# Experts' loop over pairs: the down projection of the expert before, moved ahead of the up projection

## What was changed

The loop over pairs gets another order on TensorE: the down of expert i - 1 stands ahead of the up of expert i, and likewise for the even expert; scatter and transposes come behind the up. The first part of the next pair's gather stands inside the odd up, between its second and third quarter, the second part behind the scatter. VectorE takes y_out, with the choice of the bias row ahead of it, before the activation; ScalarE copies the first part of the gather before the sigmoid. The number of instructions is the same. SyncE's list and its waits stay as they are, as do `first_up` and `last_expert`. MIDDLE is only a name moved.

```diff
--- before.py
+++ after.py
@@ -1334,6 +1334,7 @@
     numbers = const(M, "slots", ROUNDS, P)
     U, BA, BT, BY, BG = psum[:, 4 * N:6 * N], 4, 5, 6, 7
     PAIRS = E // 2
+    MIDDLE = PAIRS // 2
 
     jobs = Jobs([n for n in range(BANKS - 1) if n != mixed["last_bank"]])
     for t in range(T):
@@ -1535,8 +1536,8 @@
                     flag.append(second_flag(act))
                 with act.Fori(0, PAIRS - 1) as p:
                     i = i0 + p * 2 + 1
+                    gather_out(r * PAIRS + p + 1, 0)
                     sigmoid(i)
-                    gather_out(r * PAIRS + p + 1, 0)
                     aT_out(i)
                     gather_out(r * PAIRS + p + 1, 1)
                     sigmoid(i + 1)
@@ -1652,17 +1653,17 @@
                     gate(r, e)
                     dve.wait_ge(gathered, (r * PAIRS + p + 1) * 2)
                     choose(r, p + 1)
-                    activate(i)
-
                     dve.wait_ge(down_used, (i - 1) * DOWN + 1)
                     choose_own(e + 1, 0)
                     y_out(i - 1)
+                    activate(i)
+
                     gatedT_out(i, 1)
                     gate(r, e + 1)
-                    activate(i + 1)
                     dve.wait_ge(down_used, i * DOWN + 1)
                     choose_own(e + 2, 1)
                     y_out(i)
+                    activate(i + 1)
                 i = i0 + E - 1
                 gatedT_out(i - 1, 0)
                 gate(r, E - 1)
@@ -1746,7 +1747,7 @@
                         last = nc.tensor.matmul(gathered_bank(part, first_of_all)[:, P * k:P * k + P], hn[:, t, at:at + 2 * P - 1:2], pick[:, t].rearrange("p j s -> p (j s)"), start=t == 0, stop=t == T - 1)
                 last.then_inc(gathered, 1)
 
-            def up(i, pairs, j):
+            def up(i, pairs, j, ahead=None):
                 pe.wait_ge(bias_ready, 1)
                 pe.wait_ge(own_ready, i + 1)
                 for n in range(2):
@@ -1754,6 +1755,8 @@
                 for k in range(KC):
                     if j == 0 and k % 4 == 0:
                         pe.wait_ge(xg_ready, pairs * 2 + k // 4 + 1)
+                    if ahead is not None and k == KC // 2:
+                        gather(ahead, 0)
                     if k % 2 == 0:
                         pe.wait_ge(up_here[k // 2], (i + 1) * 16)
                     for n in range(2):
@@ -1823,17 +1826,16 @@
                 with pe.Fori(begin, end) as p:
                     i = r * E + p * 2 + 1
                     emptied(i - 1)
-                    up(i, r * PAIRS + p, 1)
                     down(i - 1, 0, r * PAIRS + p)
-                    gather(r * PAIRS + p + 1, 0)
+                    up(i, r * PAIRS + p, 1, r * PAIRS + p + 1)
+                    scatter(i - 1, 0)
+                    gather(r * PAIRS + p + 1, 1)
                     transposes(i)
-                    gather(r * PAIRS + p + 1, 1)
-                    scatter(i - 1, 0)
                     emptied(i)
+                    down(i, 1, r * (PAIRS - 1) + p)
                     up(i + 1, r * PAIRS + p + 1, 0)
-                    down(i, 1, r * (PAIRS - 1) + p)
+                    scatter(i, 1)
                     transposes(i + 1)
-                    scatter(i, 1)
 
             def last_expert(r):
                 i = r * E + E - 1
@@ -1847,12 +1849,11 @@
                 keep_busy(nc, M, bank[BG], 2)
                 last_scatter(i)
 
-            middle = PAIRS // 2
             first_up(0)
             flag = second_flag(pe)
-            pairs_of(0, 0, middle)
+            pairs_of(0, 0, MIDDLE)
             with pe.If(flag == 1):
-                pairs_of(0, middle, PAIRS - 1)
+                pairs_of(0, MIDDLE, PAIRS - 1)
                 last_expert(0)
                 with pe.Fori(1, ROUNDS) as r:
                     first_up(r)
```

## What the kernel has to compute

```python
logits = (xf @ w_router + b_router)                 # 256 tokens, 32 experts
top_val, top_idx = lax.top_k(logits, 4)
gates = softmax(top_val)
...
u = xb @ w1[e] + b1[e]                              # up: 1024 -> 2048
glu = minimum(u[:, ::2], 7.0)
lin = clip(u[:, 1::2], -7.0, 7.0)
a = glu * sigmoid(1.702 * glu) * (lin + 1.0)
yb = a @ w2[e] + b2[e]                              # down: 1024 -> 1024
...
y = zeros.at[row_tok].add(yb * row_gate[:, None])   # back to the tokens, weighed
```

## The kernel as it stood

| | us |
|---|---|
| median of three runs | 1884.37 |
| lowest and highest | 1883.65, 1886.13 |
| the profiled execution | 1885.89 |
| its span, first to last instruction | 1884.1 |
| mean granted TensorE clock in it | 0.995 |

### One profiled run, no edit

How to read it: one execution, slowest core, us unless ns; L and a number is a source line. 1 busy time by engine, 2 the same in 40 slices (tenths; PEclk the granted TensorE clock), 3 DMA queues, 4 the chain that set the end, 5 groups by cost and what they waited for, 6 DMA issues and landing times.

```text
span 1884.1 us, 24288 instructions
## 1 busy us (share of the span) xinstructions
PE 1804.4 (96%) x9788; PEld 1142.0 (61%) x9788; DVE 773.6 (41%) x1150; ACT 571.7 (30%) x911; POOL 16.6 (1%) x33
## 2 busy tenths in 40 slices
PE   7999999999999999989999999999999999999998
PEld 4799888743333333333333333336988888978886
DVE  3867655511112111121111211215676666666665
ACT  4444554410101100010100110005555545645552
POOL 0000001000000000000000000000000000000000
PEclk9999999999999999999999999999999999999999
DMA  9976755899999999999999999999455556336552
GB/s 344 334 249 230 241 198 189 298 409 426 430 430 431 430 430 431 431 429 430 430 430 432 430 429 431 431 429 347 141 179 190 191 199 204 114 111 203 196 172 100
DMA packets 155690, 592.39 MB, mean 314 GB/s; under 512 B 6735, under 2 KB 85775, under 8 KB 129120
## 3 DMA queue, kind: packets, MB, share of 16 engines
q1 hardware_dynamic: 153104, 582.90, 78.6%
q0 software_dynamic: 2512, 8.45, 1.5%
HBM read 590.26 MB, written 1.07 MB: 314 GB/s over the span
## 4 chain that ended last, share of the span: by engine, by line
PE 79%; DMA 15%; DVE 3%; ACT 2%; issue 1%; SPq 0%; DVEq 0%; ACTq 0%
PE psum L1762 18%; DMA expert_ring<-in_w_mlp_dram 13%; PE psum L426 9%; PE psum L1780 8%; PE psum L392 7%; PE psum L394 7%; PE psum L393 7%; PE psum L425 4%; PE psum L1746 4%; PE psum L410 2%; PE psum L1800 2%; PE psum L411 2%; PE psum L412 2%; ACT expert_arena L1516 1%; DMA base<-in_w_ada_dram 1%
## 5 line engine op out<-in xcount | busy, mean ns | idle before, releaser
L1762 PE MATMUL psum<-shared,expert_arena 128*64 128x512 f32 x1536 | 342.2, 597 | 18.3 <-DMA shared<-in_w_mlp_dram 18.3
L1615 DVE TENSOR_SCALAR expert_arena<-psum 128x512 f32<-128x512 f32 x32 | 22.1, 692 | 582.9 <-PE psum L1762 582.9
L1762 PEld LDWEIGHTS psum<-shared,expert_arena 128*64 128x64 f32 x1536 | 106.1, 137 | 238.3 <-issue 202.5
L426 PE MATMUL psum<-layer_x_parts,layer_w_hi 128*128 128x512 f32 x704 | 240.5, 396 | 0.4 <-DVE layer_x_parts L2112 0.4
L1522 ACT ACTIVATE expert_arena<-expert_arena 128x512 f32<-128x512 f32 x32 | 20.2, 630 | 561.7 <-DVE expert_arena L1615 561.7
L425 PE MATMUL psum<-layer_x_parts,layer_w_lo 128*128 128x256 f32 x616 | 171.8, 279 | 0.0
L353 DVE TENSOR_TENSOR mixer_w_lo<-mixer_ring,mixer_w_hi 128x1024 fp32r<-128x1024 f32 x96 | 116.3, 1222 | 88.3 <-ACT mixer_w_hi L348 87.8
L353 DVE TENSOR_TENSOR layer_w_lo<-slots_ahead,layer_w_hi 128x1024 fp32r<-128x1024 f32 x96 | 116.8, 1224 | 85.4 <-ACT layer_w_hi L348 85.4
L348 ACT CAST mixer_w_hi<-mixer_ring 128x1024 fp32r<-128x1024 f32 x96 | 100.0, 1048 | 151.9 <-PE psum L394 80.4
L426 PEld LDWEIGHTS psum<-layer_x_parts,layer_w_hi 128*128 128x128 f32 x704 | 125.8, 188 | 24.6 <-DVE layer_x_parts L2112 0.8
L392 PE MATMUL psum<-layer_w_hi,layer_x_parts 128*128 128x512 f32 (+1 forms) x368 | 134.2, 365 | 1.0 <-DVE layer_x_parts L2112 1.0
(11 more groups left out here) (321 smaller groups left out, 2641.9 us busy)
## 6 DMA issues: line engine op xcount, KB each, us to landing
shared<-in_w_mlp_dram SPq DMA_DIRECT2D x98, 2048.0 KB, 22.0
expert_ring<-in_w_mlp_dram SPq DMA_DIRECT2D x64, 2048.0 KB, 25.2
mixer_ring<-in_w_in_dram SPq DMA_DIRECT2D x38, 1024.0 KB, 5.8
slots_ahead<-in_w_mlp_dram SPq DMA_DIRECT2D x15, 2048.0 KB, 25.7
mixer_ring<-in_w_ada_dram SPq DMA_DIRECT2D x22, 1024.0 KB, 5.6
slots_ahead<-in_w_ffn_in_dram SPq DMA_DIRECT2D x22, 1024.0 KB, 5.0
memory_kv<-in_w_mlp_dram SPq DMA_DIRECT2D x15, 1024.0 KB, 24.7
kept<-in_w_mlp_dram SPq DMA_DIRECT2D x15, 1024.0 KB, 26.7
```

What stands on the lines that cost most here:

```text
L426: last = self.nc.tensor.matmul(out, hi, both[:, k].rearrange("p h s -> p (h s)"), start=k == 0, stop=k == KC - 1)
L1762: last = nc.tensor.matmul(U[CAP * h:CAP * h + CAP, N * n:N * n + N], xg[:, k, j, :], expert_slot(M, k // 2)[:, at:at + N], start=False, st ...
```

## Measured

Change in run time: +0.39%.

The median went from 1884.37 us (1883.65 to 1888.5, five runs) to **1892.61 us** (1891.85 to 1895.62, five runs), a ratio of 1.0039 [1.0028, 1.005]: slower by 8.2 us by the medians, by 5.3 to 9.4 by the interval. The prediction was 1891.1, slower. The profiled execution took 1893.33 us, its span 1891.5, its mean granted clock 0.990 (0.995 before).

What follows compares the result with a forecast made beforehand. The prediction took the full weight-load stream (about 430 GB/s, 58.49 us a pair) as the bound: +7.65 us at the start less 0.9 at the end, +6.75 on the 1884.37 median, gives 1891.1 us, range 1887.2 to 1895.5.

Steps and rivals of the forecast that it cites:

- The first pair: Stage's start: down(0) ahead of up(1) delays the first load of up(2) by 7.45 us; stream +7.65 us.
- the small second hole: Load stream before up(3)'s first load: a gap of 0.7 us where 0.5 was.
- The later pairs: TensorE's pairs: 2.2 us of new waits less 0.91 gone, 55.8 us a pair, hidden under the stream's 58.49.
- open pieces: TensorE's uncovered waits per pair: 0.95 us for the activation behind an even up, 0.6 for the copies in both experts.
- the forecast case: Whole kernel: the load stream stays the bound, 1887.6 to 1893 us, chance 0.68.
- the first rival: Every pair: clock falls make TensorE the bound, 57.7 us a pair, 1899 us; chance 0.14.
- VectorE and ScalarE: Their new orders: y_out and the gather copy, moved ahead, hold nothing up; cost nothing.
- The end: Last pairs: TensorE saves 3.6 us, but the next layer's weights and ScalarE's casts limit the gain to 0.9 us.
- The middle: Loop's second copy: TensorE's 4.9 us stop and clock fall remain, some 8 us of queued loads cover it; cost nothing.
- the end gave no more back: Rival at the last pairs: next layer's casts don't hold TensorE's 3.6 us, so +3.9 us, 1888.2; chance 0.13.
- The stream's rate did not rise: Rival in the load stream: eight queued loads for six raise its rate; 1880 us from 1.4% (436 GB/s); chance 0.05.

Runs made afterwards that it cites:

- Run 3: Kernel before the change, with 35 useless products (70 matmuls, 15.11 us) on TensorE ahead of its first pair; ratio 1.0076 to the kernel before.
- run 1: Kernel before the change in pairs 0 to 7, new order in pairs 8 to 14; ratio 0.9994 to the kernel before.
- run 5: Kernel after the change, with four more busy products in TensorE's wait behind the last scatter; ratio 1.0037 to the kernel before.
- run 9: Kernel after the change, unchanged, measured once more; ratio 1.0032 to the kernel before.
- run 10: Same kernel as run 5, timed beside the kernel after the change; ratio 1.0034 to the kernel before.
- run 4: Kernel before the change, with 35 useless products (17.06 us) on TensorE ahead of the loop's second copy; ratio 1.0023 to the kernel before.
- run 6: run 1 with the next layer's first weights loaded ahead of the final gain and memory tokens; ratio 0.9985 to the kernel before, 1881.82 us.
- run 7: Kernel after the change, with nine busy products at the end of each pair; ratio 1.0144 to the kernel before, 1912.83 us.
- run 11: Kernel before the change, only with the next layer's first weights loaded ahead of the final gain and memory tokens; ratio 1.000.

## Afterwards

### Why the prediction was right

The time came out 1.5 us above the forecast's 1891.1, inside its range, and 6.75 lies inside the measured 5.3 to 9.4.

1. **The first pair: right.** Predicted was the first load of up(2) at 403.75 on the old trace's clock, 402.29 on this one's: SyncE issues it at 402.29. The stream was to be 7.65 us later; up(29)'s last quarter is 7.66 later. Run 3 shows that the delay alone does this, run 1 that it is gone when the first pairs keep the old order. The agreement to 0.01 us is luck. In each of the four executions of this loop that were traced (this one, runs 5, 9 and 10) the issue is 7.45 us late, counted from up(0), but up(29)'s last quarter is 7.66, 7.72, 7.25 and 8.54 us late. And the small second hole, from which the sum has its last 0.2 us, did not grow: 0.4 us for 0.5, where 0.7 was predicted.
2. **The later pairs: right in size, and hidden.** 55.8 us were predicted, 56.02 measured, with open pieces of 0.93 and 0.61 us where 0.95 and 0.6 stood. I gave the clock no fall in the forecast case, and there the step was short: 13 even downs of this trace have both waits ahead of them (the first pair and the one in the middle have not), and 3 of the 13 run at 0.50, though the waits are the same as in the others (compare 502.40 and 560.12). In runs 9, 10 and 5 it is 3, 3 and 1; the pair at 502 is among them in all four executions, the others differ. The Trainium skill ("TensorE: Matmul & The Clock Gate", section "Why this matters for your kernels") says that idle gaps between bursts put the clock back to half, but it means longer gaps than the waits of these pairs. The stop in the middle agrees (5.9 us, 0.50 behind it); the falls in the pairs the rule does not foretell, so it did not speak for the first rival, though the prediction says so. Such a pair takes 57.72 us, 1.7 more, and the stream's 58.49 covers that too. The 57.7 of the first rival was right for a pair; that it comes in few pairs made the rival fall. Whether a fall in the first pairs, where little is queued, is covered as well stays open: in run 10 the down at 448.33 fell too (8.71 us), and its stream was the latest of the four.
3. **VectorE and ScalarE: right.** No wait of TensorE in the stage is for y_out or for the copy of a gather.
4. **The end: the right sum by a slightly different way.** TensorE saves 3.5 us up to the last scatter (3.6 predicted), and the copy of x is 6.65 later (6.75 predicted). But I had ScalarE's casts alone hold it. The chain after goes from the load by the first cast to VectorE, which takes the low part of these weights (L353) and, only behind that in its order, adds up the x that TensorE is to transpose (L2251): TensorE's new wait of 1.59 us is for that. A load that is late held two engines, not one. The two ways lie close together: in run 1 the chain goes by ScalarE's casts, as I had it.
5. **The middle: right.** The stop remained (5.9 us) and the clock was 0.50 behind it; no hole followed. I had put the cover at some 8 us; run 4 shows some 10.3.

What is left of the 1.5 us above the forecast has a candidate, the clock at the hand-over, which the sum had at nothing; how much of it that is stays open (runs 5, 9 and 10).

Of the rivals, the end gave no more back because of the next layer's loads, and run 6 shows that it does when these come sooner. (That rival's 1888.2 starts from 7.45 where the sum has 7.65; the difference changes no bound.) The stream's rate did not rise: 430 and 431 GB/s. The Trainium skill ("DMA: Bandwidth & Descriptors", section "Where 436 GB/s comes from") gives about 435 GB/s as the ceiling of the path into the core's memory; the trace agrees with a ceiling near there, and no run here shows what sets it.

### What to carry to other kernels

In a stage that a full load stream bounds, price a new order at two places: where the stream starts, since each microsecond by which the first slots come free later counts in full, and behind the last point at which the stream decides. What it does in between counts nothing until the engine's period exceeds the stream's (run 7) or one stop outlasts the loads already issued (run 4). If an order is good at the end and bad at the start, switch within the loop, and look at what stands behind the stage in the same queue: it decides whether a gain arrives.

### What I had not expected

- The same two waits, 0.93 and 0.61 us, leave the clock at 1.00 in 10 pairs of a trace and are followed by 0.50 in 3, two of which were others in run 9.
- Some 10.3 us of a delay in the middle go unseen by the stream, while a delay at the first pair is passed on in full (15.11 us in, 15.14 out).
- Loads brought forward and an engine made sooner were each worth nothing that the times show (runs 11 and 1); together they were worth 2.8 us by the ratio of run 6 (4.1 by the medians).
